# A hybrid decoder's small fp32 products: dealt between the products of the next dense block instead of run in bursts between blocks

**Profile.** How to read it: one execution, slowest core, us unless ns; L and a number is a source line. 1 busy time by engine, 2 the same in 40 slices (tenths; PEclk the granted TensorE clock), 3 DMA queues, 4 the chain that set the end, 5 groups by cost and what they waited for, 6 DMA issues and landing times.

```text
span 3260.5 us, 69306 instructions
## 1 busy us (share of the span) xinstructions
PE 3055.2 (94%) x29152; PEld 2620.8 (80%) x29152; DVE 1151.2 (35%) x2268; ACT 1109.4 (34%) x1945; POOL 1140.9 (35%) x664
## 2 busy tenths in 40 slices
PE   6999999987889999999999999898889899999998
PEld 5888878567778887888888887775678688888887
DVE  4222333734264336222232224247243624352210
ACT  4333332451223323333233323335412232343332
POOL 2444331423122343444434343224222124434444
PEclk9999997998898999999999999989898999999999
DMA  4333331100122232333333334211002222323233
GB/s 148 122 129 102 94 139 33 48 27 2 53 91 72 90 119 81 103 96 99 100 117 118 129 95 145 69 48 33 27 2 72 85 78 91 127 78 103 91 97 122
DMA packets 83566, 283.39 MB, mean 87 GB/s; under 512 B 13330, under 2 KB 22418, under 8 KB 80786
## 3 DMA queue, kind: packets, MB, share of 16 engines
q1 hardware_dynamic: 82050, 273.49, 26.0%
q10 hardware_dynamic: 1296, 6.65, 0.5%
HBM read 265.01 MB, written 15.09 MB: 86 GB/s over the span
## 4 chain that ended last, share of the span: by engine, by line
issue 56%; POOL 21%; PE 17%; DVE 3%; ACT 1%; POOLq 1%; DMA 0%; DVEq 0%; ACTq 0%; SPq 0%
POOL w_lo L2142 21%; PE pair L2193 5%; PE pair L408 1%; PE pair L445 1%; PE pair L419 1%; PE pair L298 1%; PE pair L2166 1%; PE pair L394 1%; PE pair L354 1%; PE pair L1059 1%; PE pair L968 1%; DVE arena L1381 1%; PE pair L1061 1%; PE pair L1049 0%; DVE arena L1479 0%
## 5 line engine op out<-in xcount | busy, mean ns | idle before, releaser
L2142 POOL TENSOR_TENSOR w_lo<-raw,w_hi 128x1024 f16<-128x1024 f32 x452 | 1004.0, 2233 | 1842.5 <-ACT w_hi L2138 1842.5
L2166 PE MATMUL pair<-h_hi,w_hi 128*128 128x260 f16 x4192 | 1161.2, 277 | 3.3 <-ACT mixed L483 1.9
L2166 PE MATMUL pair<-h_lo,w_hi 128*128 128x260 f16 x4192 | 1160.7, 277 | 0.0
L2166 PE MATMUL pair<-h_hi,w_lo 128*128 128x260 f16 x4192 | 1160.3, 277 | 0.0
L2166 PE MATMUL pair<-arena,w_hi 128*128 128x260 f16 x4096 | 689.3, 275 | 8.1 <-DVE arena L2754 8.1
L2138 ACT ACTIVATE w_hi<-raw 128x1024 f16<-128x1024 f32 x452 | 463.8, 1051 | 342.9 <-PE pair L2166 208.0
L2166 PE MATMUL pair<-arena,w_lo 128*128 128x260 f16 x2048 | 563.3, 275 | 0.0
L2166 PEld LDWEIGHTS pair<-h_hi,w_hi 128*128 128x128 f16 x4192 | 416.7, 99 | 66.2 <-issue 6.2
L2166 PEld LDWEIGHTS pair<-h_hi,w_lo 128*128 128x128 f16 x4192 | 414.3, 99 | 59.4
L2166 PEld LDWEIGHTS pair<-h_lo,w_hi 128*128 128x128 f16 x4192 | 414.4, 99 | 58.4
L2166 PEld LDWEIGHTS pair<-arena,w_hi 128*128 128x128 f16 x4096 | 401.8, 98 | 64.3 <-DVE arena L2754 9.4
(11 more groups left out here) (418 smaller groups left out, 3370.8 us busy)
## 6 DMA issues: line engine op xcount, KB each, us to landing
raw<-in_w_up SPq DMA_DIRECT2D x180, 512.0 KB, 3.5
raw<-in_w_z SPq DMA_DIRECT2D x84, 512.0 KB, 3.5
raw<-in_w_dn SPq DMA_DIRECT2D x64, 512.0 KB, 3.5
raw<-in_w_mg SPq DMA_DIRECT2D x48, 512.0 KB, 3.5
raw<-in_w_dn SPq DMA_DIRECT2D x32, 384.0 KB, 3.2
raw<-in_w_wb SPq DMA_DIRECT2D x24, 512.0 KB, 3.4
raw<-in_w_out SPq DMA_DIRECT2D x16, 512.0 KB, 3.4
arena<-in_slc_pages SPq DMA_DIRECT2D x32, 128.0 KB, 3.2
```

The lines of the kernel that those rows point to most:

```text
L2142: e.tensor_tensor(w_lo[s % 4], raw[s % 2], w_hi[s % 4], ALU.subtract).then_inc(w_split, 1)
L2166: mm = pe.matmul(out, w[s % 4][:, kw, :], xx(kx), start=(first and i == 0 and p == 0), stop=(last and i == len(ks) - 1 and p == 2))
```

**Timings so far.**

| what | value |
|---|---|
| median of 3 runs | 3262.81 us (3261.07 to 3265.43) |
| span of the profiled execution | 3260.5 us |
| TensorE busy | 3055.2 us (94%) |
| ScalarE, VectorE, GpSimd busy | 1109.4, 1151.2, 1140.9 us (34 to 35%) |
| DMA, mean | 87 GB/s |
| chain that ended last | issue 56%, GpSimd 21%, TensorE 17% |

**Task.**

```python
x = x + 0.5 * swiglu(rms_norm(x, g1), w_gu1, w_down1)
h = rms_norm(x, g)
z = h @ w_in                              # 38 dense blocks of 128 columns, and small ones
# A: sparse attention
# B: gated DeltaNet
dq = l2_normalize(silu(conv(q))) * DK ** -0.5        # square sums over each head's 128 channels
dk = l2_normalize(silu(conv(k)))
o_d, S = gated_delta_rule(dq, dk, dv, g, beta, S0)   # the samples: q.S, k.S and S += k (outer) v_new
o_d = rms_norm(o_d, dng) * silu(d_z)                 # square sums, and 1/rms spread over partitions
# C: HGRN2
S = S * f + k (outer) v ; o_h = q.S                  # the samples
o_h = rms_norm(o_h, hgg) * sigmoid(r_og)
merged = sum(sigmoid(m_g[i]) * (branch[i] @ w_branch[i]) for i in range(3))
x = x + merged @ w_out
x = x + 0.5 * swiglu(rms_norm(x, g2), w_gu2, w_down2)
```

**Modification.** The product loop of a dense block gets a callback `each(d)`, called behind each of its 48 products, which issues the share of the small products that falls to d. The burst that followed block n is so dealt inside block n + 1 (square sums of the DeltaNet output 28, states 30, spreads 33 and 34, outer products 35 to 37; in the merge blocks 1, 2, 5 to 8 and 9 to 16). The waits of a spread or outer product stand in front of its first part. Single small products stay between blocks, `oss` one block later. ScalarE's two steps for it move one block later too, and the high/low split of four output chunks in the merge moves behind the second gate block of branch 1.

```diff
+def shares(d, dense, count):
+    return range(d * count // dense, (d + 1) * count // dense)

-        def during_z(self, pe, l, zi):
...
-            if zi == 23:
-                pe.wait_ge(m["z_used"], ZT * l + 23)
-                sums(0)
-            elif zi == 24:
-                sums(1)
-            elif zi == 25:
-                w(V_, "g")
-                w(S_, "lstd")
-                pe.matmul(bank(7)[:, 128:144], upper, gd[:, 0:16], start=True, stop=True)
-                pe.matmul(bank(7)[:, 144:160], ones, gd[:, 0:16], start=True, stop=True).then_inc(*T_.step("gcl"))
+        def inside_z(self, pe, l, zi):
+            if zi not in (24, 25):
+                return None
+            g = zi - 24
+            if g == 0:
+                pe.wait_ge(m["z_used"], ZT * l + 23)
+            pe.wait_ge(S_.sem, S_.at(f"lq{g}", l))
+            def each(d):
+                for j in shares(d, 48, 17):
+                    if j < 16:
+                        i, t = j // QT, j % QT
                         at = 8 * t + 4 * g + i
                         pe.matmul(bank(7)[:, at:at + 1], sq4[g][:, i, P * t:P * t + P], ones[:, 0:1], start=True, stop=True)
+                    else:
+                        pe.matmul(bank(7)[:, 64 + 32 * g:96 + 32 * g], ones, sq4[g][:, :, T:N],
+                                  start=True, stop=True).then_inc(*T_.step(f"ls{g}"))
+            return each
+        def gate_sums(self, pe, l):
+            pe.wait_ge(V_.sem, V_.at("g", l))
+            pe.wait_ge(S_.sem, S_.at("lstd", l))
...
+        def inside_next(self, pe, l, zi):
...
+            def states(d):
+                for i in shares(d, 48, 32):
                     mm = pe.matmul(bank(6)[:, 2 * i:2 * i + 2], ss[:, i, :], sqk[:, i // 8::4, i % 8], start=True, stop=True)
+                    if i == 31:
+                        mm.then_inc(*T_.step("sk"))
+            def spread(first):
+                def each(d):
+                    for j in shares(d, 48, 8):
+                        i, t = first + j // QT, j % QT
+                        if t == 0:
+                            w(V_, f"on{i - 2}" if i >= 2 else "or")
...
+            def outer(first, count):
+                def each(d):
+                    for n in shares(d, 48, 4 * count):
+                        i, j = first + n // 4, n % 4
+                        if j == 0:
+                            w(V_, "on3" if i == 0 else f"sa{i - 2}" if i >= 2 else "sdec")
...
+            if zi == 28:
+                w(S_, "oq")
+                return square_sums
+            if zi == 30:
+                pe.wait_ge(states_in, 16 * (l + 1))
+                return states
+            if zi in (33, 34):
+                return spread(2 * (zi - 33))
+            if zi in (35, 36, 37):
+                return outer((0, 3, 6)[zi - 35], (3, 3, 2)[zi - 35])
+            return None
+        def behind_next(self, pe, l, zi):
...
-            elif zi == 30:
+            elif zi == 31:
                 w(S_, "oqs")
                 pe.matmul(bank(5)[:, 16:48], ones, rs64[:, 0:32], start=True, stop=True).then_inc(*T_.step("oss"))
...
-            elif zi == 29:
+            elif zi == 30:
                 w(V_, "so")
...
-            elif zi == 30:
+            elif zi == 31:
                 w(V_, "ov")
                 e.activation(v48, v48, ACT.Sqrt, bias=m["eps"][:, :], scale=1.0 / P).then_inc(*S_.step("ostd"))
...
+        def inside_merge(self, pe, l, n):
...
+            if n == 1:
+                pe.wait_ge(states_in, 16 * (l + 1))
+                return states
+            if n == 2:
+                w(S_, "oq")
+                return square_sums
+            if 5 <= n < 9:
+                i = n - 5
                 w(V_, "or" if i < 2 else f"on{i - 2}")
+                return spread(i)
+            if 9 <= n < 17:
+                i = n - 9
                 w(V_, "on3" if i < 2 else f"sa{i - 2}")
+                return outer(i)
...
-        def product(pe, out, s, x_hi, x_lo, ks, first, last):
+        def product(pe, out, s, x_hi, x_lo, ks, first, last, each=None, at=0):
             for i, (kw, kx) in enumerate(ks):
                 for p, (w, xx) in enumerate(((w_hi, x_hi), (w_hi, x_lo), (w_lo, x_hi))):
                     mm = pe.matmul(out, w[s % 4][:, kw, :], xx(kx), start=(first and i == 0 and p == 0),
                                    stop=(last and i == len(ks) - 1 and p == 2))
+                    if each:
+                        each(at + 3 * i + p)
...
                 for zi in range(23, 26):
-                    z_block(l, zi)
-                    D.during_z(pe, l, zi)
+                    z_block(l, zi, D.inside_z(pe, l, zi))
+                D.gate_sums(pe, l)
                 D.tensor(pe, l)
                 for zi in range(26, 38):
-                    z_block(l, zi)
-                    D.during_next(pe, l, zi)
+                    z_block(l, zi, D.inside_next(pe, l, zi))
+                    D.behind_next(pe, l, zi)
```

More of the change, by code:

```diff
@@ L956, in pool @@
             whole(3)
-        def during_z(self, pe, l, zi):
[L960 to L966, removed]
+        def inside_z(self, pe, l, zi):
[9 more added lines that the diff above has]
+                        i, t = j // QT, j % QT
                         at = 8 * t + 4 * g + i
                         pe.matmul(bank(7)[:, at:at + 1], sq4[g][:, i, P * t:P * t + P], ones[:, 0:1], start=True, stop=True)
-                pe.matmul(bank(7)[:, 64 + 32 * g:96 + 32 * g], ones, sq4[g][:, :, T:N],
-                          start=True, stop=True).then_inc(*T_.step(f"ls{g}"))
-            if zi == 23:
-                pe.wait_ge(m["z_used"], ZT * l + 23)
-                sums(0)
-            elif zi == 24:
-                sums(1)
-            elif zi == 25:
-                w(V_, "g")
-                w(S_, "lstd")
-                pe.matmul(bank(7)[:, 128:144], upper, gd[:, 0:16], start=True, stop=True)
-                pe.matmul(bank(7)[:, 144:160], ones, gd[:, 0:16], start=True, stop=True).then_inc(*T_.step("gcl"))
+                    else:
[5 more added lines that the diff above has]
+            pe.wait_ge(S_.sem, S_.at("lstd", l))
+            pe.matmul(bank(7)[:, 128:144], upper, gd[:, 0:16], start=True, stop=True)
+            pe.matmul(bank(7)[:, 144:160], ones, gd[:, 0:16], start=True, stop=True).then_inc(*T_.step("gcl"))
         def tensor(self, pe, l):
@@ L1171, in tensor @@
                 output(t)
-        def during_next(self, pe, l, zi):
+        def inside_next(self, pe, l, zi):
             def w(steps, n):
                 pe.wait_ge(steps.sem, steps.at(n, l))
-            def states(first):
-                for i in range(first, first + 16):
-                    mm = pe.matmul(bank(6)[:, 2 * i:2 * i + 2], ss[:, i, :], sqk[:, i // 8::4, i % 8], start=True, stop=True)
[L1181 to L1198, removed]
@@ new lines, in square_sums @@
+            def square_sums(d):
+                for j in shares(d, 48, 16):
+                    i, t = j // QT, j % QT
+                    mm = pe.matmul(bank(5)[:, j:j + 1], sqo[:, i, P * t:P * t + P], ones[:, 0:1], start=True, stop=True)
+                    if j == 15:
+                        mm.then_inc(*T_.step("osp"))
+            def states(d):
+                for i in shares(d, 48, 32):
+                    mm = pe.matmul(bank(6)[:, 2 * i:2 * i + 2], ss[:, i, :], sqk[:, i // 8::4, i % 8], start=True, stop=True)
+                    if i == 31:
+                        mm.then_inc(*T_.step("sk"))
@@ new lines, in spread @@
+            def spread(first):
[4 more added lines that the diff above has]
+                            w(V_, f"on{i - 2}" if i >= 2 else "or")
+                        mm = pe.matmul(bank(4 + i % 2)[:, P * t:P * t + P], v48[:, 4 * i + t:4 * i + t + 1].to_broadcast([P, P]),
+                                       ident, start=True, stop=True)
+                        if t == QT - 1:
+                            mm.then_inc(*T_.step(f"ob{i}"))
+                return each
@@ new lines, in outer @@
+            def outer(first, count):
[4 more added lines that the diff above has]
+                            w(V_, "on3" if i == 0 else f"sa{i - 2}" if i >= 2 else "sdec")
+                        mm = pe.matmul(bank(6 + i % 2)[:, P * j:P * j + P], vns[:, 4 * i + j:4 * i + j + 1].to_broadcast([P, P]),
+                                       ident, start=True, stop=True)
+                        if j == 3:
+                            mm.then_inc(*T_.step(f"vb{i}"))
+                return each
@@ new lines, in inside_next, with w @@
+            if zi == 28:
[10 more added lines that the diff above has]
+        def behind_next(self, pe, l, zi):
+            def w(steps, n):
+                pe.wait_ge(steps.sem, steps.at(n, l))
@@ L1208, in during_next @@
                 pe.matmul(bank(7)[:, 64:96], ones, kqp, start=True, stop=True).then_inc(*T_.step("sb"))
[L1209 to L1215, removed]
-            elif zi == 29:
```

(72 more changed lines are left out.)

**Forecast.** TensorE was taken to set the time where the change acts. Clock giving back 17 to 20 us per layer, against waits growing some 5 to 6, left net 12 to 14, 26 us for both layers: 3236 us, range 3217 to 3257.

**Effect.** The edit saved 1.3% of the run time.

The changed kernel took 3215.78 us, the median of 4 runs (3213.92 to 3216.60), beside 3261.94 us for the kernel before. The ratio is 0.9865, with a 95% interval of 0.9851 to 0.9878: some 46 us faster, and 1.2 us under the lower end of the range that was given.

What follows compares the result with a forecast made beforehand.

Steps and rivals of the forecast that it cites:

- The clock: In and behind bursts of one- or two-column products the granted clock falls, an estimated 22 us per layer; 17 to 20 come back.
- The rival case: Narrow products drag the clock down over the longer mixed stretches too, only added waits are left: about 3274 us; slower, chance 0.06.
- The turns of the narrow products: On TensorE a pass takes its turn like a dense product, 0.11 us; spreading saves no turns, nothing counted for hidden weight loads.
- The wide products: Spreads and outer products: a small fp32 product is two passes on TensorE, and spreading saves no turns by itself.
- The added waits: Chains lose slack at block 33, the outer products and ls1: waits grow by some 5 to 6 us per layer together.
- The other wait: ls1 ends with block 25; its square root delays the gate sums and ScalarE's next exponentials, about 3 us (an estimate).
- At the outer products: The outer products start right behind the last spread and wait another 2 to 4 us.
- some 5 to 6 us per layer: The forecast's total for how much waits grow together, set against 17 to 20 us per layer of clock.

**Why the prediction was right in its direction and too small.**

Forecast were 3236 us, a gain of 26 us; measured were 3215.78 us, a gain of 46 us. **The main cause of the gain is that narrow fp32 products, those with 1 or 2 columns, stand singly between dense products.** With these alone dealt and the wide ones (128 columns) left in bursts, the kernel took 3232.22 us, with a new wait of 9.1 us in it; with the wide ones alone dealt, 3249.90 us; the kernel before, 3259.08 us beside these two. Two effects make it up, the clock with about two thirds and cheaper turns on TensorE with about one third of it, and new waits take a part back.

*The clock: forecast, and right.* In and behind the bursts of one- and two-column products TensorE's granted clock was between 0.50 and 0.94 in the windows, down to the lower of its two levels (1.2 of 2.4 GHz); dealt, the same products run at 1.00. Windows of the kernel before around the first square sums, around DeltaNet's states and in the merge, and one inside the burst of HGRN2's states (that burst's instructions alone):

```profile
697.00:726.00 29.00, 27.91 (x193) 24.14 (x192) 3.23 (x17) 19.65 (x23) 6.39 (x3) 0.76 0.17 53
866.00:892.00 26.00, 26.00 (x183) 22.66 (x182) 4.65 (x7) 4.32 (x7) 4.27 (x3) 0.76 0.19 61
1019.30:1058.00 38.70, 38.70 (x279) 34.41 (x278) 6.92 (x7) 5.21 (x7) 11.31 (x4) 0.78 0.16 53
...
1022.00:1028.00 6.00, 6.00 (x30) 6.00 (x30) 0.50 0.19 75
```

At 0.50 a narrow pass took 6.00 / 30 = 0.20 us instead of 0.11, so (1 - clock) x length is about what a window loses: 6.9, 6.2 and 8.6 us by finer windows, 21.7 us per layer; the forecast counted 17 to 20. The rival case, that narrow products drag the clock down over the longer mixed blocks, did not come about.

*The turns of the narrow products: the step that failed.* The forecast said that spreading "saves no turns by itself" and counted nothing for hidden weight loads. It took a pass at 0.11 us in a burst, which is right (32 passes in 3.63 us), and carried that over. Dealt singly, a narrow product with both passes takes 0.14 us from its start to the next dense product's, not 0.22. With 131 of them per layer (three have 32 columns) that is 131 x 0.08 = 10.5 us, 21 us for both layers, about the size of the miss. The runs show it by undoing it. In groups of four, with the rest in place, a product costs 0.81 / 4 us and the kernel took 3238.75 us. In pairs it costs 0.37 / 2 us, and beside single ones (both with VectorE's preparation for HGRN2 moved ahead) the kernel took 13 us more, with the clock still at 1.00.

```profile
700.62 0.25 PE L979 MATMUL pair<-const,mixed 128*128 128x1 f32 x1
```

It starts 0.03 us behind the first, and the dense product 0.11 us behind it, at 700.73. So a single product takes one short step and one load in the open, and a group of n has 2n - 1 loads in the open: 0.14, 0.36 and 0.80 us, measured 0.14, 0.37 and 0.81. That it is the weights which the other passes wait for is this reading; no run varied the weights. The Trainium skill states the overlap in "TensorE: Matmul & The Clock Gate", section "Step-by-step: what each phase is for": the next tile's weights load while this tile's matmul runs; the starts above agree. Its section "LDWEIGHTS (loading the stationary operand)" gives the number of columns over 1.2 for a load in ns, which makes an estimate of 107 ns for 128 columns, and the trace's 0.11 us per narrow pass at full clock agrees; at the lower clock the trace has 0.20 us, and there the measurement decides.

*The wide products: right that they save no turns.* One with 128 columns takes 0.22 us dealt and in a burst, and the merge takes the same time either way, 257 us. What dealing them gains in the z blocks is waiting: the outer products' waits for VectorE fell from 6.6 to 2.5 us per layer. TensorE's waits, before and after (us in total, times, longest):

```profile
PE pair L1196 <- DVE arena L1601: 6.6, 2, 4.0
...
PE pair L1220 <- DVE arena L1627: 1.3, 1, 1.3
PE pair L1220 <- DVE mixed L1612: 1.2, 1, 1.2
```

*The added waits: foreseen, mis-sized.* The forecast had TensorE wait about 5 us in z block 33, which holds the first spreads, since the sums of the samples come one block (5.3 us) later and VectorE's chain from them to the reciprocal needs 10 us. It waited 8.5 us, and the first 5 us behind it ran at a clock of 0.54. The missing 3.5 us are VectorE's: from the copy of the sums to the product that releases the spreads, the chain, at 9.9 us before, now took 11.7, and its first step came 2.7 us behind the sums instead of 0.3, mostly because the scaling of the states ahead of it took 6.39 us instead of 4.43; the six dense products that now stand ahead of the first spread take 0.7 us off that. With VectorE's preparation for HGRN2 moved ahead of this chain the kernel took 3191.84 us (a ratio of 0.9798 instead of 0.9865), while the same move in the kernel before gave nothing (3261.31 us): so the change gave away some 22 to 24 us of what it had gained. The other wait, ahead of DeltaNet's core because the second square sums end later, is 1.6 us plus some 2 us up to the first transposition, near the 3 us foreseen. At the outer products 2 to 4 us were foreseen and 2.5 came. These parts of the forecast come to 10 to 12 us; its "some 5 to 6 us per layer" comes near them only with the 6.6 us that went away at the outer products taken off (3.4 to 5.4), which it does not say. Reckoned so, waits grew by 8.5 + 3.6 + 2.5 - 6.6 = 8.0 us, and the low clock behind block 33 makes it 10.4.

The sum by terms, per layer: 21.7 us of clock, 10.5 of turns, 4.1 of outer waits, less 8.5 and 2.4 (5.2 us at 0.54) at block 33 and 3.6 ahead of the core, is 21.8 us, or 44 for both layers; measured are 46. That the miss is the size of the turns is in part luck: some 3 us more clock and some 5 us more waits per layer than foreseen nearly cancel.

**What to carry to other kernels.**

A small fp32 product with one or two columns cost 0.14 us behind a long product and 0.22 us in a burst, and standing singly it left the clock at 1.00; one with 128 columns cost 0.22 us in either place. So deal the narrow ones singly, and the wide ones only where a burst of them waits. Dealing work into the next block moves its results one block later: follow each chain that hangs on them through the in-order queues of the other engines, and move what stands in them by chance out of the way. Here that was worth half as much again as the change itself (3191.84 us), and with slack for three more chains the kernel came to 3183.89 us, 0.9763 of the time before.

**What the runs showed of the hardware.**

An operation of VectorE can be longer by about the time of GpSimd's operation beside it. In the changed kernel the scaling of the sample states took 6.39 us, in the kernel with the early preparation 4.42 us. The timelines of GpSimd and VectorE in the changed kernel:

```profile
879.75 2.12 POOL L2192 TENSOR_TENSOR w_lo<-raw,w_hi 128x1024 f16<-128x1024 f32 x1 [6.96 <-ACT w_hi L2188]
...
879.76 6.39 DVE L1588 TENSOR_TENSOR arena<-arena 128x4096 f32<-128x4096 f32 x1
...
890.67 2.29 POOL L2192 TENSOR_TENSOR w_lo<-raw,w_hi 128x1024 f16<-128x1024 f32 x1 [2.53 <-ACT w_hi L2188]
...
890.90 2.35 DVE L1932 TENSOR_SCALAR arena<-arena 128x520 f32<-128x520 f32 x1
```

VectorE's started right behind GpSimd's and is longer by about that one's time; at 890.90 one that otherwise took 0.55 us took 2.35. In the kernel with the early preparation GpSimd's is the longer one:

```profile
878.92 8.51 POOL L2192 TENSOR_TENSOR w_lo<-raw,w_hi 128x1024 f16<-128x1024 f32 x2 [6.68 <-ACT w_hi L2188]
...
878.92 4.42 DVE L1588 TENSOR_TENSOR arena<-arena 128x4096 f32<-128x4096 f32 x1
```

Here VectorE kept its 4.42 us and GpSimd's two splits took 8.51 us instead of some 4.3. The Trainium skill gives a cause in "SBUF — State Buffer", section "SBUF: two separate sides": VectorE, with two inputs in SBUF or in a mode that uses two ports, and GpSimd share a pair of ports under an exclusive lock, and whichever starts first has it for its whole instruction. The durations agree, and at 879.75 and 890.67 so does the order; at 878.92 both start within the trace's hundredth of a microsecond, so that the order is not shown there. The starts differ by 0.01 us in one case and not at all in the other: which engine is held up, and so the length of a chain, can turn with a shift that small.

And a mixed block does not always keep TensorE's clock: with narrow products in groups of four the same block of the merge ran at 0.50 for 12 us in the first layer and at 1.00 in the second. Dealt singly it ran at 1.00 in the stretches shown. No run shows what decides it.
